# Expert stage of a hybrid decoder layer: chunks of one row in place of four

## The chip, the cores and the metric

The kernel runs on one core of a Trainium2 chip. The metric is the device time of one execution in microseconds, as the median of several runs. The engines are TensorE (PE, with its weight loads as PEld), VectorE (DVE), ScalarE (ACT), GpSimd (POOL) and SyncE (SP), each with a program of its own in order; they wait for each other through semaphores. Sixteen DMA engines move the data.

## The reference, cut to what matters

A decoder layer for 256 tokens of width 1024: a token mixer (attention and convolution), then a retrieval of experts. The change touches only the second part. For each token 8 heads pick 16 experts each out of 16384, and each expert is one neuron with a row of `u` and a row of `v`:

```python
def token_block(args):
    hc, ec, wc = args                       # 128 tokens, 128 experts each
    act = jax.nn.gelu(jnp.einsum('cd,ced->ce', hc, u[ec]))
    coef = (act.astype(jnp.float32) * wc).astype(hc.dtype)
    return jnp.einsum('ce,ced->cd', coef, v[ec])
```

`ec` comes from top-16 lists over two sets of 128 scores per head, combined to 256 candidates and cut to 16 again; `wc` is the softmax of their scores.

## The kernel before

**Rows.** The tokens stand on the 128 partitions, in two token tiles. A "row" in this kernel is one gather for a whole token tile: for expert number e of each of the 128 tokens, GpSimd's indirect DMA (L501) brings that token's own row of `u` and `v` side by side, 2 x 1024 floats, 1 MB in all. There are 2 x 128 = 256 such rows, numbered n. The table `row_places` gives each a buffer: 12 of them up to row 83, 16 from row 84 (`LATE`) on, named in the profile by the tensors they lie in (qk, pair, ring, hT, arena, spare). Row n goes out once the row that had its buffer has been used (`p_row_used`), and once its indices are there (`v_idx`).

**Chunks and units.** Four rows are a chunk c (`CH`), 32 chunks a token tile, 64 in all. Four chunks, 16 rows, are a unit k: one head's experts. What is done with a row:
- VectorE multiplies its `u` half with the normed tokens `h2` and sums over 1024 (`expert_dots`, L1367), which gives `dot`.
- ScalarE takes the gelu of `dot` (`coefficients`, L994), VectorE multiplies it with the weight (L1371), which gives `cf`, and ScalarE makes a diagonal matrix of `cf` by scaling the identity (L997, one copy per row).
- TensorE multiplies the diagonal with the `v` half, 2 x 512 columns, and adds it up in PSUM (`expert_chunk`, L762; four matmul records per row in the trace). Its last matmul releases the row.

The gelu and the product at L1371 are taken once per chunk, for four rows together. The last three chunks are the exception (`LAST = 3`): there each row is a share of its own, with a gelu and a product each. The functions `shares_of` and `shares_done` make the shares and count them for the semaphores `a_gl` and `v_cf`.

**What stands around it.** The order on each engine is written out by hand. VectorE's program interleaves the chunks with the retrieval of later units: `retrieve(k, 0)` picks the top 16 of the two score sets, part 1 those of the candidates, part 2 decodes them into indices (L1338, `v_idx`). After the dots of chunk 4k+1, 4k+2 and 4k+3 come the three parts for unit k+2. At the start the order is tighter: `first_unit()`, chunk 0, `token_norms(1)` (norms of the second token tile), `retrieve(1, 0)`, chunk 1, `retrieve(1, 1)`, `retrieve(1, 2)`, chunk 2, `retrieve(2, 0)`, `retrieve(2, 1)`, chunk 3, `retrieve(2, 2)`. So row 16, the first of unit 1, waits for what VectorE does after chunk 1.

TensorE's program runs the query projection and the scores of the experts' keys (L528, L789, L774; 22 steps) between the chunks, from chunk 0 to chunk 16. ScalarE's program has `coefficients(0)`, then the second tile's norms (L963, L970), the copies of query and scores out of PSUM (L1013, L1002, L977), then `coefficients(1)` and so on; one exp of a unit's weights with a table load before and after it (L983, L986) stands in each unit.

Of the kernel before, what the change touches and what calls it, by code (L numbers as in the profile page):

```python
# [91 lines left out]
WQ_ORDER = [m for m, ts in STEPS if TT - 1 in ts]  # L92
EARLY = 7
DEEP = 4
LAST = 3


C_BADA, C_GPM, C_GOM, C_GPF, C_GOF, C_CB, C_LG, C_LB, C_CW = 0, 48, 56, 64, 72, 80, 88, 96, 104
# [56 lines left out]
def shares_of(c):  # L155

    return [(s, s + 1) for s in range(CH)] if c >= TT * CPT - LAST else [(0, CH)]


def shares_done(c):  # L160

    return c + (CH - 1) * max(0, c - (TT * CPT - LAST))

# [1389 lines left out]
```

How the kernel before makes its waits and increments, by code:

```python
    def link(self, ins):  # L176
        self.eng.wait_ge(self.sem, self.add(ins))
# [206 lines left out]
        @block.sync  # L384
# [15 lines left out]
            def load(n):  # L400
                if PRIOR[n] >= 0:
                    sp.wait_ge(ring_used, used(PRIOR[n]))
                if n == T_OUT:
                    sp.wait_ge(v_mx, 2 * NU)
                if n == T_OUT + 4:
                    sp.wait_ge(p_o, GROUPS * TT)
                if n == T_WQ + 5:
                    sp.wait_ge(ring_used, T_WQ)
                sp.dma_start(tile_at[SLOT[n]], a["w_stream"][n]).then_inc(ring_in[SLOT[n]], 16)
            for n in range(RING, T_REV):
                load(n)
            sp.wait_ge(a_rev, 1)
            sp.dma_start(rev_dram, revsb[:, 0:REV].unsqueeze(1).broadcast_to((HEADS, COPIES, REV))
                         ).then_inc(rev_out, 16)
            for n in range(T_REV, TILES):
                load(n)
                i = n - T_W1 - 2
                if i == 0:
                    sp.wait_ge(ada_used, 48)
                if 0 <= i < 8:
                    ls = slice(i * CMP_L // 8, (i + 1) * CMP_L // 8)
                    sp.dma_start(w1[:, ls, :], a["w1k"][:, ls, :]).then_inc(w1_in, 16)
            for t in range(TT):
                for hf in range(2):
                    sp.wait_ge(v_out, 2 * t + hf + 1)
                    sp.dma_start(out[t * P:(t + 1) * P, hf * 512:(hf + 1) * 512],
                                 x[:, t, hf * 512:(hf + 1) * 512]).then_inc(o_done, 16)
            sp.wait_ge(o_done, 32 * TT)
```

## Time and profile before

| | |
|---|---|
| median of 3 runs | 1092.74 us (1092.47 to 1096.87) |
| the profiled execution | 1091.43 us, of which the span of the trace is 1089.7 us |
| PE busy | 953.8 us, 88% of the span |
| DVE busy | 730.2 us, 67% |
| POOL busy | 331.0 us, 30% |
| ACT busy | 285.9 us, 26% |
| moved by DMA | 363.48 MB, mean 334 GB/s |
| gathers (L501) | 256 rows of 1 MB, first issued at 408 us, last landed at 1078.85 us |
| chain that ended last | PE 51%, DMA 37%, DVE 5% |

The expert stage fills the span from 408 us to the end, and up to about 622 us other matmuls run between its chunks. A busy share over the span mixes the token mixer with this stage. So the stage has to be read from stretches of its own: the slices of the page show what each fortieth of the span moved, the busy time by stretch cuts finer, and the timelines show single instructions, with the idle time before each and what ended it.

### The profile page before, as it was taken

What the parts mean: (1) busy time and instruction counts of PE and PEld (TensorE: products, weight loads), DVE (VectorE), ACT (ScalarE), POOL (GpSimd) and SP (SyncE); (2) the same over time, 40 slices, a digit from 0 to 9 for tenths busy, and PEclk for the clock granted to TensorE, in tenths of its full rate; (3) what the DMA queues carried; (4) which work ended last, traced back from release to release, by engine and by line L of the source; (5) the groups of instructions that cost most, each with busy time, mean ns of one, the idle gap of its engine ahead of it and who ended that gap; (6) DMA issues with size and microseconds to landing.
All of it is one profiled execution on the core that took longest, in us unless ns stands there. A gap on an engine that the chain in (4) does not pass through costs nothing.

```text
span 1089.7 us, 11009 instructions
## 1 busy us (share of the span) xinstructions
PE 953.8 (88%) x3311; PEld 570.6 (52%) x3311; DVE 730.2 (67%) x1918; ACT 285.9 (26%) x784; POOL 331.0 (30%) x324
## 2 busy tenths in 40 slices
PE   5999999999999998899989987677878788678787
PEld 4888888877644674555545532232333333233232
DVE  6699898724456145788657667677677668668554
ACT  2111122225456122232313122122132112212222
POOL 0101003011000003344434474544545544444330
PEclk9999999999999999999999999998889989989899
DMA  9967649886100709899999999999999999999994
GB/s 363 403 255 229 253 155 352 334 300 129 64 20 6 285 1 382 361 412 420 422 422 422 422 423 422 423 423 422 424 423 423 424 422 423 424 422 423 423 423 166
DMA packets 63560, 363.48 MB, mean 334 GB/s; under 512 B 7515, under 2 KB 8171, under 8 KB 30476
## 3 DMA queue, kind: packets, MB, share of 16 engines
q0 software_dynamic: 43136, 292.59, 66.0%
q1 hardware_dynamic: 20364, 70.18, 17.5%
q8 instruction: 27, 0.44, 0.2%
q14 instruction: 33, 0.27, 0.1%
HBM read 361.15 MB, written 1.59 MB: 333 GB/s over the span
## 4 chain that ended last, share of the span: by engine, by line
PE 51%; DMA 37%; DVE 5%; POOL 2%; SPq 2%; ACT 2%; issue 2%; POOLq 0%; ACTq 0%; DVEq 0%
DMA arena<-in_peer_uv,idx 31%; PE pb L528 18%; PE pb L762 16%; DMA ring<-in_peer_uv,idx 4%; PE pb L679 2%; PE pb L692 2%; PE pb L649 2%; PE pb L702 2%; DVE arena L1367 2%; DMA arena<-in_w_ada 2%; PE pb L559 1%; PE pb L789 1%; POOL arena L501 1%; PE pb L743 1%; PE pb L662 1%
## 5 line engine op out<-in xcount | busy, mean ns | idle before, releaser
L762 PE MATMUL pb<-arena,sig 128*128 128x512 f32 x416 | 195.1, 621 | 28.2 <-ACT sig L997 28.2
L762 PE MATMUL pb<-ring,sig 128*128 128x512 f32 x260 | 130.0, 637 | 47.0 <-ACT sig L997 47.0
L528 PE MATMUL pb<-hT,ring 128*128 128x256 f32 x752 | 162.8, 379 | 0.5 <-ACT arena L852 0.5
L1367 DVE CUSTOM_DVE_ANT_0 arena<-arena,sig 128x1024 f32<-128x1024 f32 x104 | 125.0, 1224 | 53.8 <-DMA arena<-in_peer_uv,idx 53.4
L528 PEld LDWEIGHTS pb<-hT,ring 128*128 128x128 f32 x752 | 142.7, 190 | 21.1 <-ACT arena L852 1.7
L501 POOL DMA_INDIRECT arena<-in_peer_uv,idx x104 | 121.7, 1170 | 104.2 <-PE pb L762 85.6
L762 PEld LDWEIGHTS pb<-arena,sig 128*128 128x128 f32 x416 | 81.2, 198 | 136.3 <-issue 136.2
L994 ACT ACTIVATE gl<-dot 128x4 f32<-128x4 f32 (+1 forms) x73 | 15.0, 205 | 440.1 <-DVE dot L1367 399.4
L1367 DVE CUSTOM_DVE_ANT_0 ring<-ring,sig 128x1024 f32<-128x1024 f32 x65 | 79.5, 1226 | 48.2 <-DMA ring<-in_peer_uv,idx 47.6
L762 PEld LDWEIGHTS pb<-ring,sig 128*128 128x128 f32 x260 | 49.9, 199 | 116.1 <-issue 115.9
L501 POOL DMA_INDIRECT ring<-in_peer_uv,idx x65 | 73.0, 1122 | 120.9 <-PE pb L762 102.5
L762 PE MATMUL pb<-qk,sig 128*128 128x512 f32 x160 | 83.8, 663 | 28.3 <-ACT sig L997 28.2
L1124 DVE SCALAR_TENSOR_TENSOR y<-arena,cols,y x240 | 95.2, 478 | 0.0
L997 ACT ACTIVATE sig<-ident,cf 128x128 f32<-128x128 f32 x256 | 82.7, 390 | 16.8 <-DVE cf L1371 16.6
L501 POOL DMA_INDIRECT qk<-in_peer_uv,idx x40 | 45.4, 1134 | 134.0 <-PE pb L762 78.0
L1367 DVE CUSTOM_DVE_ANT_0 qk<-qk,sig 128x1024 f32<-128x1024 f32 x40 | 49.3, 1232 | 30.5 <-DMA qk<-in_peer_uv,idx 29.9
L762 PEld LDWEIGHTS pb<-qk,sig 128*128 128x128 f32 x160 | 31.8, 208 | 70.5 <-issue 70.5
L454 POOL DMA_DIRECT2D arena<-in_w_ada x32 | 17.1, 540 | 167.9 <-DVE modst L1073 130.2
L1215 DVE CUSTOM_DVE_ANT_0 pair<-pb,arena 128x128 f32<-128x128 f32 (+1 forms) x64 | 20.3, 355 | 37.2 <-PE pb L649 34.8
L1073 DVE CUSTOM_DVE_ANT_0 arena<-arena,sc 128x1024 f32<-128x1024 f32 x32 | 37.9, 1222 | 9.8 <-DMA arena<-in_w_ada 9.2
L762 PE MATMUL pb<-hT,sig 128*128 128x512 f32 x72 | 38.0, 656 | 0.3 <-ACT sig L997 0.3
L762 PE MATMUL pb<-pair,sig 128*128 128x512 f32 x72 | 37.6, 648 | 0.0
(274 smaller groups left out, 1273.0 us busy)
## 6 DMA issues: line engine op xcount, KB each, us to landing
ring<-in_w_stream SPq DMA_DIRECT2D x85, 512.0 KB, 7.1
arena<-in_w_ada POOLq DMA_DIRECT2D x32, 512.0 KB, 11.5
arena<-in_w_ada SPq DMA_DIRECT2D x12, 512.0 KB, 13.3
arena<-in_w1k SPq DMA_DIRECT2D x8, 512.0 KB, 9.1
arena<-in_w_stream SPq DMA_DIRECT2D x8, 512.0 KB, 6.7
spare<-in_w_stream SPq DMA_DIRECT2D x6, 512.0 KB, 7.6
sig<-in_w_ada SPq DMA_DIRECT2D x4, 512.0 KB, 15.3
arena<-in_w1v POOLq DMA_DIRECT2D x1, 2048.0 KB, 8.1
```

The lines of the kernel that those rows point to most:

```text
L501: nc.gpsimd.indirect_dma_start(out=rowat[PLACE[n]], out_offset=None, in_=a["peer_uv"], in_offset=bass.IndirectOffsetOnAxis(ap=idx[:, c, e: ...
L528: last = mm(pb[:, bank, 0:SEQ], w[:, k * P:(k + 1) * P], src[:, k, :], start=(k == 0), stop=(k == DT - 1))
L649: mm(pb[:, n % 2, 0:2 * keys], qT[0:DQK, h, tt * P:(tt + 1) * P], kT[0:DQK, g, 1:3, 0:keys], start=True, stop=True).then_inc(p_s, 1)
L679: last = mm(o, V[:, kb, (b * GROUPS + g) * DV:(b * GROUPS + g + 1) * DV], PT[:, gi % 2, b * (tt + 1) + kb, :], start=False, stop=((b, kb) ...
L692: last = mm(pb[:, MERGE_BANK[q], side * P:(side + 1) * P], tile_at[SLOT[tile]][:, k * P:(k + 1) * P], hT[:, k, t * P:(t + 1) * P], start=( ...
L702: last = mm(pb[:, 4, 0:SEQ], ring[:, SLOT[T_CO + j], k * P:(k + 1) * P], y[:, k, :], start=(k == 0), stop=(k == DT - 1))
L762: last = mm(pb[:, 4 + 2 * t + hf, :], diag[:, c % DEEP, e, :], rowat[PLACE[n]][:, D + hf * 512:D + (hf + 1) * 512], start=(i == 0 and e == ...
L997: fn(diag[:, b, s, :], ident[:, :], ACT.Copy, scale=cf[:, b, s:s + 1]).then_inc(a_dg, 1)
L1073: V_.tensor_tensor_reduce(out=w[:, s, :], in0=w[:, s, :], in1=cact, scale=1.0, scalar=0.0, op0=ALU.mult, op1=ALU.add, accum_out=modst[:, s ...
L1124: ins = V_.scalar_tensor_tensor(out=y[:, j, :], in0=upad[:, j, k:k + SEQ], scalar=w, in1=y[:, j, :], op0=ALU.mult, op1=ALU.add)
L1215: V_.tensor_tensor_reduce(out=S[:, n % 4, b, 0:keys], in0=pb[:, n % 2, b * keys:(b + 1) * keys], in1=tb[:, h, SEQ - keys:SEQ], scale=-SCAL ...
L1367: V_.tensor_tensor_reduce(out=u, in0=u, in1=h2[:, c // CPT, :], scale=1.0, scalar=0.0, op0=ALU.mult, op1=ALU.add, accum_out=dot[:, c % DEE ...
```

## The change

One number is changed. All 64 chunks fall under the branch that only the last three took.

```diff
-LAST = 3
+LAST = 64
```

The two functions that read it are, in both kernels:

```python
def shares_of(c):
    return [(s, s + 1) for s in range(CH)] if c >= TT * CPT - LAST else [(0, CH)]

def shares_done(c):
    return c + (CH - 1) * max(0, c - (TT * CPT - LAST))
```

What it does to the programs: VectorE has 183 products at L1371 more (3 in each of 61 chunks), ScalarE 183 gelus more, the number of dots, of diagonal copies and of matmuls is unchanged. The programs of TensorE, GpSimd and SyncE keep their instructions and order.

VectorE at chunk 1, before. The ISA rows are the dots of rows 4 to 7 and the reading of their sums (each pair is one dot); `cf` is the coefficient, `i16f` the first step of `retrieve(1, 1)`:

```order
L1367 ISA ring,dot<-ring,sig 128x1024 [waits row_in4,v_chain]
L1367 ISA dot 128x1
L1367 ISA hT,dot<-hT,sig 128x1024 [waits row_in5]
L1367 ISA dot 128x1
L1367 ISA arena,dot<-arena,sig 128x1024 [waits row_in6]
L1367 ISA dot 128x1
L1367 ISA arena,dot<-arena,sig 128x1024 [waits row_in7]
L1367 ISA dot 128x1
L1371 TENSOR_TENSOR cf<-gl,wgt 128x4 [waits a_gl]
```

and after, from the second instruction of the chunk on:

```order
L1367 ISA dot 128x1
L1371 TENSOR_TENSOR cf<-gl,wgt 128x1 [waits a_gl]
L1367 ISA hT,dot<-hT,sig 128x1024 [waits row_in5]
L1367 ISA dot 128x1
L1371 TENSOR_TENSOR cf<-gl,wgt 128x1 [waits a_gl]
L1367 ISA arena,dot<-arena,sig 128x1024 [waits row_in6]
L1367 ISA dot 128x1
L1371 TENSOR_TENSOR cf<-gl,wgt 128x1 [waits a_gl]
L1367 ISA arena,dot<-arena,sig 128x1024 [waits row_in7]
L1367 ISA dot 128x1
L1371 TENSOR_TENSOR cf<-gl,wgt 128x1 [waits a_gl]
L1321 CAST i16f<-i 128x32
```

The product of each row, which waits for ScalarE's gelu (`a_gl`), has moved between the dots; the retrieval comes behind the fourth.

ScalarE at chunk 0, before; `gl` is the gelu, `sig<-ident,cf` the diagonal copy, and L1025 begins the norms of the second token tile:

```order
L994 ACTIVATE gl<-dot 128x4 [waits v_dot]
L997 ACTIVATE sig<-ident,cf 128x128 [waits v_cf]
L997 ACTIVATE sig<-ident,cf 128x128 x3
L1025 ACT_TABLE_LOAD
L1025 ACTIVATE turned<-eps 128x1
L963 ACTIVATE y,ss<-pb 128x1024 [waits ring_used]
```

and after:

```order
L994 ACTIVATE gl<-dot 128x1 [waits v_dot]
L997 ACTIVATE sig<-ident,cf 128x128 [waits v_cf]
L994 ACTIVATE gl<-dot 128x1 [waits v_dot]
L997 ACTIVATE sig<-ident,cf 128x128 [waits v_cf]
L994 ACTIVATE gl<-dot 128x1 [waits v_dot]
L997 ACTIVATE sig<-ident,cf 128x128 [waits v_cf]
L994 ACTIVATE gl<-dot 128x1 [waits v_dot]
L997 ACTIVATE sig<-ident,cf 128x128 [waits v_cf]
L1025 ACT_TABLE_LOAD
L1025 ACTIVATE turned<-eps 128x1
L963 ACTIVATE y,ss<-pb 128x1024 [waits ring_used]
```

Of the four diagonal copies that stood behind the only gelu, one is left behind the last gelu.

## Rows read from the trace of the kernel before

**Rows 1.** page, slices of the span: GB/s in each fortieth

```profile
GB/s 363 403 255 229 253 155 352 334 300 129 64 20 6 285 1 382 361 412 420 422 422 422 422 423 422 423 423 422 424 423 423 424 422 423 424 422 423 423 423 166
```

**Rows 2.** busy by stretch: length, PE, PEld, DVE, ACT, POOL, PEclk, DMA share, GB/s

```profile
430.00:435.00 5.00, 2.86 (x7) 1.83 (x8) 3.27 (x4) 2.81 (x8) 0.00 (x0) 0.59 1.03 431
436.00:457.00 21.00, 18.57 (x86) 11.72 (x86) 13.68 (x43) 5.78 (x17) 5.87 (x4) 0.96 1.01 419
457.00:461.00 4.00, 4.00 (x21) 2.56 (x20) 3.93 (x8) 0.00 (x0) 2.75 (x2) 1.00 0.27 62
461.00:468.00 7.00, 4.99 (x16) 2.44 (x15) 6.49 (x29) 4.63 (x10) 4.50 (x5) 1.00 0.94 349
468.00:540.00 72.00, 71.92 (x252) 41.98 (x251) 53.98 (x137) 17.29 (x53) 34.30 (x30) 1.00 1.01 422
540.00:1078.85 538.85, 438.81 (x999) 195.12 (x998) 370.59 (x921) 129.68 (x350) 241.99 (x207) 0.93 1.00 417
```

**Rows 3.** timeline of GpSimd: start, us, what, [idle before, releaser]

```profile
457.95 1.89 POOL L501 DMA_INDIRECT ring<-in_peer_uv,idx  x1 [12.92 <-DVE idx L1338]
...
476.57 0.94 POOL L501 DMA_INDIRECT qk<-in_peer_uv,idx  x1 [3.58 <-PE pb L762]
```

**Rows 4.** timeline of VectorE, chunk 1 to start of chunk 2

```profile
440.70 1.22 DVE L1367 CUSTOM_DVE_ANT_0 ring<-ring,sig 128x1024 f32<-128x1024 f32 x1
...
451.84 0.16 DVE L1371 TENSOR_TENSOR cf<-gl,wgt 128x4 f32<-128x4 f32 x1 [6.47 <-ACT gl L994]
...
457.50 0.17 DVE L1338 SCALAR_TENSOR_TENSOR idx<-e 128x16 int32<-128x16 f32 x1
...
457.80 1.22 DVE L1367 CUSTOM_DVE_ANT_0 arena<-arena,sig 128x1024 f32<-128x1024 f32 x1
```

**Rows 5.** timeline of ScalarE, copies of chunk 0 and gelu of chunk 1

```profile
427.80 1.28 ACT L997 ACTIVATE sig<-ident,cf 128x128 f32<-128x128 f32 x4 [0.23 <-issue]
...
451.61 0.20 ACT L994 ACTIVATE gl<-dot 128x4 f32<-128x4 f32 x1
```

**Rows 6.** timeline of VectorE where two chunks of the steady part meet

```profile
807.05 1.22 DVE L1367 CUSTOM_DVE_ANT_0 arena<-arena,sig 128x1024 f32<-128x1024 f32 x1
...
808.19 1.22 DVE L1367 CUSTOM_DVE_ANT_0 arena<-arena,sig 128x1024 f32<-128x1024 f32 x1
...
809.75 0.16 DVE L1371 TENSOR_TENSOR cf<-gl,wgt 128x4 f32<-128x4 f32 x1 [0.33 <-ACT gl L994]
809.83 1.22 DVE L1367 CUSTOM_DVE_ANT_0 ring<-ring,sig 128x1024 f32<-128x1024 f32 x1
```

**Rows 7.** timeline of VectorE and ScalarE, a row of the last chunks

```profile
1059.12 1.23 DVE L1367 CUSTOM_DVE_ANT_0 qk<-qk,sig 128x1024 f32<-128x1024 f32 x1 [0.81 <-DMA qk<-in_peer_uv,idx]
...
1060.62 0.16 DVE L1371 TENSOR_TENSOR cf<-gl,wgt 128x1 f32<-128x1 f32 x1 [0.27 <-ACT gl L994]
...
1060.81 0.40 ACT L997 ACTIVATE sig<-ident,cf 128x128 f32<-128x128 f32 x1 [0.23 <-DVE cf L1371]
...
1061.60 1.22 DVE L1367 CUSTOM_DVE_ANT_0 qk<-qk,sig 128x1024 f32<-128x1024 f32 x1 [0.82 <-DMA qk<-in_peer_uv,idx]
```

**Rows 8.** timeline of TensorE, products with gathered rows

```profile
463.49 7.10 PE L762 MATMUL pb<-arena,sig 128*128 128x512 f32 x16 [2.01 <-ACT sig L997]
...
474.35 1.95 PE L762 MATMUL pb<-qk,sig 128*128 128x512 f32 x4
...
568.25 3.75 PE L762 MATMUL pb<-qk,sig 128*128 128x512 f32 x4 [3.56 <-ACT sig L997]
...
1078.64 1.96 PE L762 MATMUL pb<-arena,sig 128*128 128x512 f32 x4 [0.51 <-ACT sig L997]
```

**Rows 9.** groups by form, 540 to 1080 us: gelus of whole chunks

```profile
L994 ACT ACTIVATE gl<-dot 128x4 f32<-128x4 f32 x51 | 10.5, 205 | 365.3 <-DVE dot L1367 324.6 <-PE pb L762 40.7
```

**Rows 10.** waits, 540 to 1079 us: us in total, times, longest

```profile
DVE arena L1367 <- DMA arena<-in_peer_uv,idx: 50.3, 48, 2.5
...
DVE ring L1367 <- DMA ring<-in_peer_uv,idx: 40.2, 41, 2.5
```

## The prediction

> **What bounds the kernel now.** I read the slices of the page first: what the DMA engines move per slice. From the nineteenth slice to the last but one it stands at 420 to 424 GB/s without a dip [rows 1]. The only part of the expert stage that differs is its beginning, so I cut that finer with busy time by stretch [rows 2]. The reader is to see five stretches there: 419 GB/s up to 457 us, 62 GB/s from 457 to 461, 349 GB/s up to 468, then 422 and 417 GB/s to the landing of the last row. In the long stretch from 540 us the DMA share is 1.00 while VectorE is busy 370.59 of 538.85 us and TensorE 438.81. So from the first gather to the last landing the stage is a transfer of 256 rows of 1 MB, and only two things move its end: DMA time with nothing queued, and what follows the last landing.
>
> The hole at 457 to 461 us has its cause in the timeline of GpSimd [rows 3]: the first 16 rows are out, and the seventeenth (row 16) goes out at 457.95, after 12.92 us in which GpSimd waited for VectorE's indices of the second unit. VectorE's timeline says why they are late [rows 4]: the four dot products of chunk 1 begin at 440.70 and are back to back, then VectorE stands 6.47 us (from 445.37) for ScalarE's gelu, starts the coefficients at 451.84, retrieves, and writes the indices at 457.50. ScalarE could not give that gelu before 451.61 [rows 5]: ahead of it in its queue stand the second token tile's norms and the query and score copies, which wait for TensorE.
>
> **The change, part by part.** TensorE's and GpSimd's instructions and their order stay as they are. VectorE gets three more coefficient products per chunk, and each one stands, with its wait for ScalarE, between two dot products. ScalarE gets three more gelus per chunk.
>
> *Price of one round trip.* In a chunk of the steady part [rows 6] the last dot starts at 808.19, the product of coefficients at 809.75, the next dot at 809.83: 1.64 us from dot to dot with a trip between, where the dots without one start 1.14 us apart (807.05 to 808.19). The last three chunks already run row by row, which shows the form itself [rows 7]: dot at 1059.12, product at 1060.62, which is 1.50 us, and with the same 0.08 us to the next start 1.58. So a trip costs between 0.44 and 0.50 us of VectorE; I take 0.50, from the row where a dot waits right behind it. ScalarE's one copy behind the gelu (0.40 us) is over long before the next dot is.
>
> *Start of the stage: the term that counts.* Two edits meet.
> First, chunk 0. ScalarE's four diagonal copies behind its only gelu take 1.28 us from 427.80 [rows 5]; after the change three of them are made while rows still land, and one of 0.40 us is left [rows 7]. ScalarE comes free 1.28 - 0.40 = 0.88 us earlier, and with it the chain of norms, query copies and TensorE products that ends in the gelu at 451.61, which moves to 450.73. If that chain is partly held by something else, the gain is less, down to 0.
> Second, chunk 1. Today its four dots lie in the shadow of VectorE's wait for ScalarE: done at 445.4, six microseconds before the gelu. After the change the dot of its second row may not start before the first row's coefficient is made. Three dots leave the shadow and come behind ScalarE's release: from the first row's product, 3 x 1.64 = 4.92 us to the fourth's. Retrieval of the second unit follows that. Net: 4.92 - 0.88 = +4.04 us for the indices, so row 16 is issued at about 462.0 in place of 457.95. With 1.58 per row and the gain of 0.88 it is 3.9, with no gain at all 4.9.
> The DMA engines have emptied their queue at 457 us in both kernels, since the rows in flight are the same 16. So the hole grows by those 4.0 us. Who waits: GpSimd, and behind it every later transfer.
>
> *Does anything give the 4 us back, or add to them?* Rows 20 to 31 are released by chunks 2 to 4 on TensorE. Chunk 2's dots start at 457.80 + 4.0 = 461.8, its first product at 463.4, its last at 468.3, so TensorE starts the chunk at about 464.1 (463.49 now, [rows 8]) and is fed one row each 1.64 us, a little faster than the 1.78 us that a row costs it (a quarter of the 7.10 us of a whole chunk, [rows 8]). Chunk 3 starts on VectorE after two parts of retrieval (5.9 us, as from 451.92 to 457.80, [rows 4]), at 474.2, and its first row is ready for TensorE at 476.3; today TensorE starts it at 474.35. It ends 2.0 us later than now, and the row that now goes out at 476.57 goes out at 478.6 [rows 3]. That is a delay of 2.0 against a stream that is itself 4.0 late, so the queue is deeper there than now, and today it did not run dry (422 GB/s from 468 on, [rows 2]). After that TensorE leads again. From there the stage is a DMA stream shifted by 4.0 us, with none of it to be made up at 422 GB/s.
>
> *The steady part.* 51 chunks of the old form run from 540 us on [rows 9]; three trips more in each are 51 x 3 x 0.50 = 76.5 us of VectorE. Its waits for landing rows in the same stretch are 50.3 us for one group of buffers and 40.2 for the next, 90.5 in only two of six [rows 10]. So the trips fit into idle time; cover left is at least 14 us, and more by the other groups. If a trip cost more than 0.59 us on VectorE, these two groups' cover would be used up. Priced at nothing. A row's coefficient now comes up to three landings earlier, so slots come free earlier; that too is priced at nothing, since issue is not what the DMA engines lack (share 1.00).
>
> *The end.* Already row by row in both kernels: 0.
>
> **Sum.** 1091.43 (the profiled execution) + 4.0 = 1095.4. The median of the runs, 1092.74, lies 1.31 above that execution; on that basis the forecast is 1092.74 + 4.0 = **1096.7 us**. Its own range is 1095 to 1098.5, from 3.9 and 4.9 and about 1 us between medians. A change under 0.5% (5.5 us) can hardly be told from none by measuring this kernel.
>
> **Rivals.**
> *A second hole (slower).* TensorE stands from the end of the query column of chunk 1 to 464.1, about 3.7 us where it now stands 2.01 [rows 8]. After a stand of 3.56 us its granted clock was at the lower level: the four matmuls of a row took 3.75 us in place of some 1.9 [rows 8]. If the same happens here, one or two rows of chunk 2 are released up to 3.6 us later (two rows by 1.8), and rows 22 and 23 with them; the place that decides is the row now issued at 471 to 476 us. From a lateness of more than the 2.0 us of extra depth the queue runs dry again. That adds up to 3.5 us: 1100. For it: the stands grow at just this place. Against: those few microseconds have a queue of four new rows before them.
> *The hole is absorbed (no change, 1092.7).* If the indices were not what row 16 waits for after all, or ScalarE's earlier release is worth more than 0.88 because TensorE's products move with it into a higher clock, the hole stays. TensorE's first matmuls of chunk 0 run at the lower level (granted clock 0.59 at 430 to 435 us, [rows 2]), so up to 2 us could come from there.
> *TensorE falls behind.* Rows now come singly, with a stand between them. At the tail that is already so: 0.51 us of stand before a row, and the row takes 1.96 us, the upper level [rows 8]. If instead two rows in three were at the lower level (four matmuls 3.44 us), a row would take 2.87 on the mean against 2.48 per landing (1059.12 to 1061.60, [rows 7]); 204 rows after 540 us x 0.39 = 80 us, so 1173. It decides from a mean of 2.48. The Trainium skill, "TensorE: Matmul & The Clock Gate", section "A second HAM failure mode: psum-queue depth-cycling", says that frequent small idles between groups of matmuls can make the clock swing and cost throughput; by that rule this rival would be the case, and the tail speaks against it, as its fully split rows stay at the upper level.
> *VectorE becomes the bound (slower).* A unit of 16 rows costs 16 x 1.64 = 26.2 and three parts of retrieval, 3 x 2.94 = 8.8 [rows 4], some 35 to 35.7 with the weights' sum, against 16 x 2.48 = 39.7. It decides from a trip of 0.75. At 0.85, thirteen units are 1.6 us late each: 1092.7 + 21 = 1114.
> *A gain.* Only if work after the last landing shrank or the stream had unused room; neither is in the rows. At most some 6 us, 1086.
>
> **How the numbers follow.** Forecast 0.72; second hole 0.13; absorbed 0.09; TensorE behind 0.02; VectorE the bound 0.02; gain 0.02. The range takes the forecast, the absorbed case and the second hole: 1092.5 to 1100. Faster by over 0.5%: 0.02. Slower by over 0.5% (above 1098.2): the second hole and the two bounds, 0.17, and 0.05 of the forecast's upper end: 0.22. The rest, 0.76, within 0.5%.
>
> **What would show it.** Round trips of 1.6 us between dots that don't wait for landings; the gelu of chunk 1's first row at 450.7; its fourth coefficient at 455.9; row 16 issued at 462.0; the hole of the DMA engines four microseconds longer and 422 GB/s behind it to the end; VectorE's waits for landings in the steady part down by some 70 us, with no hole. Wrong it is if row 16 goes out before 460, if a second stretch under 400 GB/s stands after 468 us, or if VectorE never waits for a landing in some unit.

## The result and the profile after

| | before | changed |
|---|---|---|
| median of 22 runs each | 1092.7 us | 1096.1 us |
| lowest to highest | 1091.3 to 1096.87 | 1093.45 to 1101.97 |
| profiled execution: span | 1089.7 us | 1092.0 us |

The ratio is 1.0026, with a 95% interval of 1.0017 to 1.0036: about 2.8 us slower, 1.9 to 3.9; the two medians lie 3.4 us apart. The forecast was 1096.7, with +4.0 us, and the measured time lies in its range. How the 4.0 us were put together held less well, and that is what the rest is about.

The slices of the changed kernel, GB/s, to be held against [rows 1]:

```profile
GB/s 364 404 249 222 261 155 337 328 313 122 64 31 3 287 1 374 366 406 420 421 423 422 423 422 422 423 422 422 424 423 422 423 422 422 425 423 422 423 423 155
```

The busy time by stretch, with the same columns as [rows 2]:

```profile
430.00:435.00 5.00, 2.33 (x9) 1.38 (x10) 2.74 (x4) 2.81 (x8) 0.89 (x1) 1.00 1.02 428
436.00:457.00 21.00, 18.57 (x88) 11.82 (x87) 12.00 (x41) 7.19 (x22) 4.37 (x4) 1.00 1.01 422
457.00:461.00 4.00, 2.26 (x18) 1.83 (x16) 3.76 (x10) 0.00 (x0) 0.55 (x1) 1.00 0.58 227
461.00:468.00 7.00, 5.45 (x7) 2.36 (x8) 5.89 (x22) 3.28 (x9) 5.78 (x5) 0.55 0.76 274
468.00:540.00 72.00, 72.00 (x253) 42.16 (x252) 58.29 (x171) 26.56 (x82) 30.70 (x30) 1.00 1.01 420
540.00:1081.00 541.00, 443.39 (x1002) 191.00 (x1001) 394.16 (x1075) 175.78 (x501) 226.53 (x208) 0.94 1.00 417
```

The stage is still one stream at 417 to 422 GB/s with a hole near 460 us, now 227 and 274 GB/s in the two stretches of the hole in place of 62 and 349. From 468 us on the rates are the same to within 2 GB/s, with VectorE 394.16 us busy in place of 370.59. So far it is the picture that was forecast. But the stretches are cut from the start of the span, and the whole expert stage begins 1.53 us later in this execution. GpSimd's timeline, before the change and after it, where the first row of each is row 0:

```profile
408.06 1.00 POOL L501 DMA_INDIRECT qk<-in_peer_uv,idx  x1 [53.80 <-DVE idx L1388]
```

```profile
409.59 1.01 POOL L501 DMA_INDIRECT qk<-in_peer_uv,idx  x1 [53.80 <-DVE idx L1388]
...
460.45 1.88 POOL L501 DMA_INDIRECT ring<-in_peer_uv,idx  x1 [19.00 <-DVE idx L1338]
...
478.27 0.93 POOL L501 DMA_INDIRECT qk<-in_peer_uv,idx  x1 [3.85 <-PE pb L762]
```

No instruction ahead of row 0 is different, and over all the profiles of this study row 0 goes out between 407.67 and 410.06 us; the 1.53 us are not the change's. Every time that follows is therefore counted from the issue of row 0 in its own profile. Row 16 goes out 50.86 us after row 0, where it was 49.89: the indices come 0.97 us later, not 4.0. The dot of the last row starts at 671.65 in place of 670.79, 0.86 us later, and what follows it is the same 10.8 us. The profiled executions are 2.34 us apart (1093.77 and 1091.43 us), of which 1.53 lie ahead of row 0; the changed kernel's is the second fastest of its 22, 2.3 us under their median. So this profile shows less than a third of the measured 2.8 us.

Where do the 0.86 us stand? In the hole, and at the very end. The 20 us from 42 us after row 0, before and after:

```profile
450.06:470.06 20.00, 16.44 (x55) 8.51 (x54) 17.26 (x57) 6.56 (x17) 8.52 (x7) 1.00 0.83 324
```

```profile
451.59:471.59 20.00, 16.71 (x45) 8.05 (x44) 17.76 (x60) 6.98 (x18) 7.99 (x7) 0.83 0.84 322
```

and the last 12 us up to the dot of the last row, before and after:

```profile
1066.85:1078.85 12.00, 11.14 (x26) 4.53 (x25) 6.64 (x15) 3.02 (x10) 0.00 (x0) 1.00 0.42 177
```

```profile
1069.24:1081.24 12.00, 9.48 (x21) 3.33 (x20) 6.70 (x15) 3.03 (x10) 0.00 (x0) 1.00 0.36 151
```

Against a stream of 422 GB/s the hole has grown by 20 x 2/422 = 0.1 us. In the last 12 us less was moved, at a DMA share of 0.36 in place of 0.42, so the stream ran out more slowly: 12 x 26/422 = 0.7 us. The later issue of row 16 by 0.97 us hardly reached the transfers in this execution; the end of the stream did the rest.

Why was row 16 late by 0.97 and not by 4.0 us? VectorE at chunk 1 of the changed kernel, for [rows 4]:

```profile
441.23 1.23 DVE L1367 CUSTOM_DVE_ANT_0 ring<-ring,sig 128x1024 f32<-128x1024 f32 x1
...
449.63 0.16 DVE L1371 TENSOR_TENSOR cf<-gl,wgt 128x1 f32<-128x1 f32 x1 [7.17 <-ACT gl L994]
449.70 1.22 DVE L1367 CUSTOM_DVE_ANT_0 hT<-hT,sig 128x1024 f32<-128x1024 f32 x1
...
451.20 0.16 DVE L1371 TENSOR_TENSOR cf<-gl,wgt 128x1 f32<-128x1 f32 x1 [0.27 <-ACT gl L994]
...
452.77 0.16 DVE L1371 TENSOR_TENSOR cf<-gl,wgt 128x1 f32<-128x1 f32 x1 [0.27 <-ACT gl L994]
...
454.34 0.16 DVE L1371 TENSOR_TENSOR cf<-gl,wgt 128x1 f32<-128x1 f32 x1 [0.27 <-ACT gl L994]
...
460.01 0.18 DVE L1338 SCALAR_TENSOR_TENSOR idx<-e 128x16 int32<-128x16 f32 x1
```

The mechanism stands there as forecast. The dot of row 4 (441.23) is done in the shadow of the wait; the three others stand behind ScalarE's release, 1.57 us apart, and the fourth coefficient follows the first by 4.71 us (449.63 to 454.34), where 4.92 had been worked out. Then comes the retrieval, and the indices at 460.01. But the first coefficient is far too early: ScalarE's release of chunk 1, for [rows 5], stands at

```profile
429.20 0.40 ACT L997 ACTIVATE sig<-ident,cf 128x128 f32<-128x128 f32 x1 [0.23 <-issue]
...
449.40 0.19 ACT L994 ACTIVATE gl<-dot 128x1 f32<-128x1 f32 x1
```

449.40 - 409.59 = 39.81 us after row 0, where it was 43.55 (451.61 - 408.06). It moved by 3.74 us. Of these, 0.88 are the earlier release that was forecast, and 0.13 come from row 3, whose dot starts that much earlier after row 0 in this execution (17.90 for 18.03 us). TensorE has the rest. First the kernel before the change, then the changed one:

```profile
432.14 1.22 PE L774 MATMUL pb<-qk 128*128 128x128 f32 x4 [4.64 <-ACT qk L1013]
433.15 3.62 PE L762 MATMUL pb<-qk,sig 128*128 128x512 f32 x4
```

```profile
432.67 0.71 PE L774 MATMUL pb<-qk 128*128 128x128 f32 x4 [3.64 <-ACT qk L1013]
433.21 1.88 PE L762 MATMUL pb<-qk,sig 128*128 128x512 f32 x4
...
462.55 10.05 PE L762 MATMUL pb<-arena,sig 128*128 128x512 f32 x16 [3.29 <-ACT sig L997]
...
476.12 1.88 PE L762 MATMUL pb<-qk,sig 128*128 128x512 f32 x4
```

The four products of scores took 1.22 us and row 0's four matmuls 3.62; after the change 0.71 and 1.88. Before, TensorE had stood for 4.64 us and worked at its lower level (granted clock 0.59 at 430 to 435 us, 1.2 GHz); after, it had stood for 3.64 us and worked at the upper one (1.00, 2.4 GHz). That is 3.74 - 0.88 - 0.13 = 2.73 us more of head start. Against it, chunk 2 now starts after a stand of 3.29 us at the lower level and takes 10.05 us where it took 7.10, and its slower releases did no harm: row 24 goes out at 478.27, 68.68 after row 0 (68.51 before). The Trainium skill, "TensorE: Matmul & The Clock Gate", section "What's actually happening", says that the lower level is the state at rest and activity lifts it. The profile of chunk 0 alone, below, agrees: behind a stand the four matmuls of row 0 took 3.09 us, and those of the next row 1.88.

Last the steady part, the waits from 540 to 1082 us for [rows 10]:

```profile
DVE ring L1367 <- DMA ring<-in_peer_uv,idx: 25.0, 30, 2.1
DVE arena L1367 <- DMA arena<-in_peer_uv,idx: 19.3, 25, 1.5
```

VectorE's waits for landings in these two groups went from 90.5 to 44.3 us, and in all six groups from 138.9 to 73.2. The round trips were paid from them, as forecast.

### The profile page after: what moved, and what is told of

It is laid out like the page before. It is cut to its first block, busy times and chain, and to the rows that moved or that the text cites. A ratio compares the mean times of both kernels' runs of the same rounds, so it can differ in the third digit from the quotient of the medians.

```text
span 1092.0 us, 11375 instructions
## 1 busy us (share of the span) xinstructions
PE 957.0 (88%) x3311; PEld 565.9 (52%) x3311; DVE 756.1 (69%) x2101; ACT 341.9 (31%) x967; POOL 310.2 (28%) x324
## 4 chain that ended last, share of the span: by engine, by line
PE 51%; DMA 36%; DVE 5%; ACT 2%; SPq 2%; issue 2%; POOL 1%; POOLq 0%; DVEq 0%; ACTq 0%
DMA qk<-in_peer_uv,idx 19%; PE pb L528 19%; PE pb L762 16%; DMA ring<-in_peer_uv,idx 8%; DMA arena<-in_peer_uv,idx 6%; PE pb L679 2%; PE pb L692 2%; PE pb L649 2%; PE pb L702 2%; DMA arena<-in_w_ada 2%; PE pb L789 2%; PE pb L743 1%; DMA arena<-in_w1k 1%; DVE qk L1367 1%; PE pb L662 1%
## 5 line engine op out<-in xcount | busy, mean ns | idle before, releaser
L762 PE MATMUL pb<-arena,sig 128*128 128x512 f32 x416 | 208.7, 651 | 41.9 <-ACT sig L997 41.9
L994 ACT ACTIVATE gl<-dot 128x1 f32<-128x1 f32 x256 | 51.9, 203 | 371.5 <-DVE dot L1367 369.4
L762 PEld LDWEIGHTS pb<-arena,sig 128*128 128x128 f32 x416 | 84.0, 207 | 160.2 <-issue 159.8
L762 PE MATMUL pb<-ring,sig 128*128 128x512 f32 x260 | 126.3, 617 | 30.5 <-ACT sig L997 30.5
L501 POOL DMA_INDIRECT arena<-in_peer_uv,idx x104 | 113.2, 1089 | 136.9 <-PE pb L762 121.7
L997 ACT ACTIVATE sig<-ident,cf 128x128 f32<-128x128 f32 x256 | 102.9, 402 | 58.3 <-DVE cf L1371 57.4
L1371 DVE TENSOR_TENSOR cf<-gl,wgt 128x1 f32<-128x1 f32 x256 | 41.1, 161 | 84.9 <-ACT gl L994 84.6
L501 POOL DMA_INDIRECT ring<-in_peer_uv,idx x65 | 68.3, 1052 | 109.1 <-PE pb L762 87.2
L501 POOL DMA_INDIRECT qk<-in_peer_uv,idx x40 | 42.7, 1067 | 132.9 <-PE pb L762 76.4
L918 ACT ACTIVATE pair<-pair,nm 128x128 f32<-128x128 f32 (+1 forms) x64 | 28.6, 447 | 32.5 <-DVE nm L1215 32.4
```

The lines of the kernel that those rows point to most:

```text
L501: nc.gpsimd.indirect_dma_start(out=rowat[PLACE[n]], out_offset=None, in_=a["peer_uv"], in_offset=bass.IndirectOffsetOnAxis(ap=idx[:, c, e: ...
L762: last = mm(pb[:, 4 + 2 * t + hf, :], diag[:, c % DEEP, e, :], rowat[PLACE[n]][:, D + hf * 512:D + (hf + 1) * 512], start=(i == 0 and e == ...
L918: fn(S[:, n % 4, b, 0:keys], S[:, n % 4, b, 0:keys], ACT.Exp, scale=-1.0, bias=nm[:, n % 2, b:b + 1], accum_out=Z[:, n % 2, b:b + 1]).then ...
L994: fn(gl[:, b, lo:hi], dot[:, b, lo:hi], ACT.Gelu_apprx_tanh).then_inc(a_gl, 1)
L997: fn(diag[:, b, s, :], ident[:, :], ACT.Copy, scale=cf[:, b, s:s + 1]).then_inc(a_dg, 1)
L1371: V_.tensor_tensor(cf[:, c % DEEP, lo:hi], gl[:, c % DEEP, lo:hi], wgt[:, c, lo:hi], ALU.mult).then_inc(v_cf, 1)
```

## The experiments

Each was timed against the kernel before on the same chip. That kernel had a median of 1092.25 us beside the four experiments with sets of chunks, 1092.72 beside "indices early", "indices early, rows", the extra products and the load on VectorE, and 1092.88 beside the other four, so the ratios are to be compared and not the medians. The ratios have their 95% interval, and the last three columns are read from one profiled execution of each kernel: the gelu of chunk 1, the issue of row 16 and the dot of row 255, all in us after the issue of row 0.

| kernel | median, us | ratio to before | gelu of chunk 1 | row 16 | last dot |
|---|---|---|---|---|---|
| before | 1092.7 | | 43.55 | 49.89 | 670.79 |
| changed | 1096.1 | 1.0026 (1.0017 to 1.0036) | 39.81 | 50.86 | 671.65 |
| rows everywhere but in chunk 1 | 1093.5 | 1.0008 (0.9997 to 1.0019) | 41.50 | 47.84 | 670.25 |
| rows in chunk 1 alone | 1096.73 | 1.0043 (1.0029 to 1.0056) | 43.90 | 54.95 | 674.22 |
| rows in chunk 0 alone | 1091.55 | 0.9996 (0.9983 to 1.0009) | 41.60 | 47.94 | 669.50 |
| rows from chunk 4 on | 1094.22 | 1.0015 (1.0002 to 1.0027) | 43.85 | 50.18 | 671.78 |
| indices early | 1089.64 | 0.9977 (0.9960 to 0.9993) | 43.16 | 48.46 | 668.21 |
| the same again | 1091.23 | 0.9979 (0.9970 to 0.9989) | 44.52 | 48.23 | 668.87 |
| indices early, rows | 1090.8 | 0.9986 (0.9969 to 1.0004) | 43.57 | 47.27 | 669.23 |
| extra products ahead of chunk 0 | 1090.52 | 0.9984 (0.9965 to 1.0003) | 40.83 | 47.17 | 668.14 |
| indices early, more instructions | 1091.57 | 0.9993 (0.9982 to 1.0004) | 43.73 | 47.43 | 669.39 |
| indices early, rows, release by chunk | 1090.0 | 0.9970 (0.9959 to 0.9982) | 43.21 | 46.92 | 669.64 |
| the best combination | 1089.64 | 0.9966 (0.9953 to 0.9979) | 42.30 | 47.48 | 668.35 |
| load on VectorE | 1146.43 | 1.0492 (1.0448 to 1.0535) | 42.59 | 53.64 | 724.66 |

### Which chunk's rows cost

The number `LAST` becomes a set of chunks:

```diff
-LAST = 3
+SPLIT = [1, 61, 62, 63]
...
-    return [(s, s + 1) for s in range(CH)] if c >= TT * CPT - LAST else [(0, CH)]
+    return [(s, s + 1) for s in range(CH)] if c in SPLIT else [(0, CH)]
...
-    return c + (CH - 1) * max(0, c - (TT * CPT - LAST))
+    return c + (CH - 1) * sum(1 for i in SPLIT if i < c)
```

**Chunk 1 alone.** 

> Only chunk 1 (and the last three, as before) is handled row by row. Theory: the whole of the loss without any of the gain of chunk 0: row 16 is issued 4.7 us later against row 0 than before the change, and the kernel takes 4 to 4.7 us more than before, about 1097.2, which is more than the full change adds. Rival (spread over the stage): within 0.3 us of before.

Measured: 1.0043, that is +4.7 us (3.2 to 6.1). By the ratios, the rows of this one chunk cost at least as much as those of all 61 changed chunks together; the two intervals just overlap. VectorE and GpSimd:

```profile
452.81 0.16 DVE L1371 TENSOR_TENSOR cf<-gl,wgt 128x1 f32<-128x1 f32 x1 [9.78 <-ACT gl L994]
...
457.53 0.16 DVE L1371 TENSOR_TENSOR cf<-gl,wgt 128x1 f32<-128x1 f32 x1 [0.27 <-ACT gl L994]
...
463.19 0.17 DVE L1338 SCALAR_TENSOR_TENSOR idx<-e 128x16 int32<-128x16 f32 x1
```

```profile
408.68 1.01 POOL L501 DMA_INDIRECT qk<-in_peer_uv,idx  x1 [53.79 <-DVE idx L1388]
...
463.63 1.89 POOL L501 DMA_INDIRECT ring<-in_peer_uv,idx  x1 [18.56 <-DVE idx L1338]
```

The wait for the gelu ends at 452.81, the fourth coefficient stands at 457.53, 4.72 us later, and row 16 goes out 54.95 us after row 0, 5.06 later than before. The dot of the last row is 3.43 us later, so about two thirds of row 16's delay reached the end. The term of chunk 1 is shown, in its place and at its size. Row 24 goes out at 75.01 in place of 68.51, and the 20 us after the hole (470.68 to 490.68) moved 415 GB/s, a small further loss.

**All but chunk 1**, with `SPLIT = [0] + list(range(2, 64))`. 

> Every chunk is handled row by row except chunk 1, which keeps its single gelu. Theory (the loss is three dots of chunk 1 that come behind ScalarE's release and push the indices of unit 1): the loss of 3 x 1.58 = 4.7 us is gone and the earlier release of ScalarE after chunk 0 is left, so the indices come 0.9 to 3.7 us earlier than before the change and the kernel is 0.9 to 3 us FASTER than before, about 1090 to 1092. Rival (the loss comes from round trips spread over the whole stage): it stays at about +3 us, 1096. Row 16 is issued some 49 us after row 0 or sooner by the theory.

Measured: 1.0008, +0.9 us (-0.3 to +2.1). Row 16 goes out 47.84 after row 0, as the theory had it. But the last dot is only 0.54 us earlier for 2.05 us at row 16, and the time is not below that of before, as the theory had it. The two stretches from above place the miss: the hole is smaller (358 for 324 GB/s, 1.6 us), and the last 12 us up to the last dot move less (134 for 177 GB/s, 1.2 us). This profile has a second finding: its program is that of the changed kernel up to chunk 0, but TensorE did row 0 at the lower level (3.30 us) after a stand of 3.63 us, and the gelu of chunk 1 came 2.05 us earlier, not 3.74.

**Chunk 0 alone**, with `SPLIT = [0, 61, 62, 63]`. 

> Only chunk 0 (and the last three) is handled row by row. Theory: ScalarE comes free 0.9 us earlier and TensorE's chunk 0 with it; where TensorE then works at the upper level of its clock, 2.9 us more. Gelu of chunk 1 relative to the first gather: 0.9 us earlier at the lower level, 3.7 us at the upper. Kernel 0.9 to 3.5 us faster than before, 1089.5 to 1092. Rival (chunk 0's split is worth nothing, the profiled change only had luck with the clock): no difference, and TensorE's first products of chunk 0 at the lower level as before.

Measured: 0.9996 (0.9983 to 1.0009): a gain cannot be told from none, where 0.9 to 3.5 us had been expected. The profile has the gelu of chunk 1 at 41.60, 1.95 us earlier, between the two cases that were named. Chunk 0 on TensorE began at the lower level and got to the upper one within row 0:

```profile
432.60 1.22 PE L774 MATMUL pb<-qk 128*128 128x128 f32 x4 [3.75 <-ACT qk L1013]
433.62 3.09 PE L762 MATMUL pb<-qk,sig 128*128 128x512 f32 x4
436.55 1.88 PE L762 MATMUL pb<-pair,sig 128*128 128x512 f32 x4
```

**From chunk 4 on**, with `SPLIT = list(range(4, 64))`. 

> Chunks 4 to 63 are handled row by row, chunks 0 to 3 in the old form. 168 round trips more than before, all behind the hole. Theory (they fit into VectorE's waits for landing rows): no difference to before, within 0.5 us, with VectorE's waits for landings about halved. Rival (part of the loss lies in the steady part): +1 to +3 us.

Measured: 1.0015 (1.0002 to 1.0027), +1.6 us (0.2 to 2.9). The start of this kernel is that of before (row 16 at 50.18). So the rows from chunk 4 on are not free, against the theory and against the prediction, though the interval comes near to nothing. Its last dot is 0.99 us later, with the stream's end at 139 for 177 GB/s (1.1 us). Chunk 1's +4.7, chunk 0's -0.4 and these +1.6 add up to 5.9 where the full change shows 2.8 (1.9 to 3.9). The intervals are wide, and the parts need not add: with chunk 0 by rows, TensorE's level there differed from one profile to the next.

### Is it the indices?

The last two parts of unit 1's retrieval are put ahead of chunk 1's dots:

```diff
             retrieve(1, 0)
+            retrieve(1, 1)
+            retrieve(1, 2)
             for c in range(1, TT * CPT):
...
-                if c == 1:
-                    retrieve(1, 1)
-                    retrieve(1, 2)
-                elif c == 2:
+                if c == 2:
```

**Indices early, whole chunks.** 

> The kernel before the change with one move: the last two parts of unit 1's retrieval stand ahead of chunk 1's dots in VectorE's program. Theory (the DMA hole is there because row 16 waits for these indices): the 5.9 us of retrieval and 4.6 us of dots fit between the end of the first part (440.7) and ScalarE's gelu (451.6), so the indices are there at about 446.6, row 16 goes out when row 4 has been used (about 454.5), the hole of 3.3 to 4.6 us is gone, and the kernel takes 3.3 to 4.5 us less, 1088.2 to 1089.5. Rival (the DMA stream makes up for a hole, or something else limits the start): under 1 us.

Measured: 0.9977 (0.9960 to 0.9993), -2.5 us. The last dot is 2.58 us earlier. VectorE, ScalarE and GpSimd of this kernel:

```profile
448.02 0.17 DVE L1338 SCALAR_TENSOR_TENSOR idx<-e 128x16 int32<-128x16 f32 x1
...
448.32 1.23 DVE L1367 CUSTOM_DVE_ANT_0 ring<-ring,sig 128x1024 f32<-128x1024 f32 x1
```

```profile
453.02 0.21 ACT L994 ACTIVATE gl<-dot 128x4 f32<-128x4 f32 x1 [0.94 <-DVE dot L1367]
```

```profile
458.32 1.07 POOL L501 DMA_INDIRECT ring<-in_peer_uv,idx  x1 [14.29 <-PE pb L762]
```

The indices are there at 448.02, and row 16 still goes out only at 458.32, now behind TensorE (14.29 us of wait): its buffer is row 4's, and row 4's dot has moved behind the retrieval to 448.32, so that the gelu of chunk 1 waits 0.94 us for VectorE. The move closes the hole by half. This is the stretch of 20 us from 42 us after row 0, where the kernel before had 324 GB/s:

```profile
451.86:471.86 20.00, 17.85 (x53) 9.24 (x54) 18.96 (x62) 6.35 (x17) 7.44 (x8) 0.91 0.94 376
```

324 and 376 GB/s where a stream without a hole has 422: 20 x (1 - 324/422) = 4.6 us lost before, 2.2 now.

**The same again.** 

> The kernel with the indices early and whole chunks once more, as the yardstick of this group on the same chip. Expected: 2.5 to 3 us less than before, about 1089.6; the stretch from row 63's dot to row 255's within 0.7 us of its first profile (483.5).

Measured: 0.9979 (0.9970 to 0.9989), practically the same ratio. Its stretch from the dot of row 63 to that of row 255 is 484.48 us, where the first profile of this kernel had 483.53: the same kernel differs by 0.95 us, more than the 0.7 expected.

**The same with rows everywhere.** 

> The same move in the changed kernel (all chunks row by row). Theory: the indices no longer wait behind chunk 1's round trips, so the change costs nothing any more: the same time as the move alone, within 1 us, about 1089. Rival (the round trips cost elsewhere too): it keeps the 3 us above the other.

Measured: 0.9986 (0.9969 to 1.0004), about 1 us above the two others, inside the intervals. The 4.7 us of chunk 1 are gone: with the indices early, the change costs little. That is the theory's main point. The last microsecond of it is not shown, as the intervals overlap.

### Is it TensorE's level?

```diff
             query_columns(3)
+            for _ in range(5):
+                mm(pb[:, 4, :], ident[:, :], h2[:, 0, 0:512], start=True, stop=True)
             subkey_scores(2)
```

> The kernel before the change, with five more products on TensorE (their result is overwritten) in the stand before the scores ahead of chunk 0, so that TensorE has no stand of 4.6 us there. Theory (the stand ahead of chunk 0 decides at which clock level chunk 0 runs, and that is worth up to 2.9 us of ScalarE's release): granted clock 1.00 at 430 to 440 us, gelu of chunk 1 some 2.9 us earlier against row 0, kernel about 2.5 us faster than before, 1090. Rival (the clock there is off the path): no difference.

TensorE and ScalarE of this kernel, in the old form of whole chunks (two lines are inserted behind L811, so the gelu of L994 stands at L996 here; TensorE's products are at their old lines):

```profile
428.04 4.46 PE L813 MATMUL pb<-sig,ident 128*128 128x512 f32 x10
432.86 0.71 PE L774 MATMUL pb<-qk 128*128 128x128 f32 x4 [0.36 <-ACT qk L1015]
433.41 1.88 PE L762 MATMUL pb<-qk,sig 128*128 128x512 f32 x4
```

```profile
449.60 0.20 ACT L996 ACTIVATE gl<-dot 128x4 f32<-128x4 f32 x1
```

The extra products fill the stand, chunk 0 runs at the upper level (1.88 us), and the gelu of chunk 1 comes at 449.60 - 408.77 = 40.83, 2.72 us earlier than before the change, although the four products of scores start at the same 24.09 us after row 0 (24.08 before). Row 16 is 2.72 us earlier too, and the last dot 2.65. So TensorE's level in chunk 0 is on the path, and worth 2.7 us of the hole. The time, 0.9984 (0.9965 to 1.0003), agrees with it but does not show it by itself.

What does the changed kernel do when that level is not given? The kernel of the next section is the changed one up to chunk 7 (its lines are moved by one to three), and its profile answers. GpSimd, TensorE and ScalarE:

```profile
410.06 1.00 POOL L502 DMA_INDIRECT qk<-in_peer_uv,idx  x1 [53.81 <-DVE idx L1391]
...
463.70 1.89 POOL L502 DMA_INDIRECT ring<-in_peer_uv,idx  x1 [18.87 <-DVE idx L1339]
```

```profile
434.23 1.18 PE L775 MATMUL pb<-qk 128*128 128x128 f32 x4 [4.74 <-ACT qk L1014]
435.20 3.14 PE L763 MATMUL pb<-qk,sig 128*128 128x512 f32 x4
```

```profile
452.65 0.19 ACT L995 ACTIVATE gl<-dot 128x1 f32<-128x1 f32 x1
```

Row 3 came 1.0 us later after row 0 here, TensorE stood 4.74 us and began at the lower level, and the gelu of chunk 1 came only 0.96 us earlier than before the change (42.59). Row 16 goes out at 463.70 - 410.06 = 53.64, 3.75 us later than before, and the 20 us from 42 us after row 0 moved 271 GB/s. So of two executions of the same order of instructions one has row 16 late by 0.97 us and the other by 3.75; both are 4.71 us less the head start, 3.74 and 0.96. With the 2.05 and 1.95 us of the two other kernels that have chunk 0 by rows and the indices in their old place, the four head starts have a mean of 2.2 us. By that estimate row 16 would be 2.5 us late on the mean, which would fit a median of +2.8; how the level falls in the runs that were only timed is not recorded.

### Is VectorE's cover as large as thought?

One more operation ahead of each dot from chunk 8 on, in the changed kernel:

```diff
+                        if c >= 8:
+                            V_.tensor_tensor(extra[:, :], h2[:, c // CPT, 0:512], h2[:, c // CPT, 512:512 + 512], ALU.add)
                         V_.tensor_tensor_reduce(out=u, in0=u, in1=h2[:, c // CPT, :], scale=1.0,
```

> The changed kernel with an operation of 0.69 us more on VectorE ahead of each dot from chunk 8 on. Its cover in the steady part is 39.7 us of transfer per 16 rows against 16 x 1.58 + 9.5 = 34.7 us. Theory: with 16 x 0.65 = 10.4 us more the sum is 45.1, so VectorE is the bound by 5.4 us per unit over the 12 units that carry retrieval: +60 us or so, about 1156, and the DMA engines fall below 400 GB/s. Rival (the cover is much larger than that, since VectorE still waits for landings): under 20 us.

Measured: 1.0492, +53.7 us against the kernel before. Two stretches and two of the added operations:

```profile
600.00:700.00 100.00, 79.92 (x188) 34.91 (x188) 88.39 (x224) 29.80 (x88) 55.72 (x41) 0.95 1.01 422
800.00:900.00 100.00, 75.42 (x143) 29.70 (x142) 86.22 (x216) 30.48 (x82) 47.46 (x35) 0.86 0.91 359
```

```profile
770.72 0.69 DVE L1369 TENSOR_TENSOR extra<-sig 128x512 f32<-128x512 f32 x1
...
772.90 0.69 DVE L1369 TENSOR_TENSOR extra<-sig 128x512 f32<-128x512 f32 x1
```

From one row to the next it is now 2.18 us (770.72 to 772.90), so 16 rows (34.9 us) and the 9.5 of retrieval and weights' sum (35.7 - 26.2 in the prediction) take 44.4 us against 39.7 of transfer, 4.7 more; over the 12 units with retrieval 56 us. VectorE falls behind while the buffers still hold rows: up to 700 us the stream runs at 422 GB/s, between 800 and 900 at 359. By the same sum the changed kernel has 16 x 1.575 + 9.5 = 34.7 us, a cover of 5 us per unit. This kernel loses what the sum says, so the cover is about as large as thought.

### What costs in the steady part?

Three kernels with the indices early. The first adds about as many small instructions as the rows do (378 on the two engines; the rows add 366), with whole chunks and no round trip:

```diff
+                    for i in range(3 if c >= 4 else 0):
+                        fn(spin[:, i:i + 1], eps[:, :], ACT.Copy)
...
+                        if s < hi - 1 and c >= 4:
+                            V_.tensor_copy(spin[:, 4 + s:5 + s], eps[:, :])
```

> The kernel with the indices early and whole chunks, and from chunk 4 on three tiny operations more per chunk on ScalarE and three on VectorE (a column of one element, results unused): as many instructions as the handling by rows adds, but no round trip between dots and no earlier release. It asks where the 1 to 2 us come from that the handling by rows still costs behind the start. Theory A (the number of instructions, with their fetches over the same DMA engines): the stretch from row 63's dot to row 255's takes 484.8 us in place of 484.0 and the kernel 1 to 1.5 us more than with the early indices alone, about 1091. Theory B (round trips or releases row by row): no difference to the early indices alone, about 1089.6.

Measured: 0.9993 (0.9982 to 1.0004), by the ratio 1.5 us above the indices alone on the same chip (0.9979), by the medians 0.3. The second holds the releases back until a chunk is used:

```diff
-                    g.wait_ge(p_row_used, BEFORE[n][1] + 1)
+                    g.wait_ge(p_row_used, BEFORE[n][1] + 1 if n < 84 else (BEFORE[n][1] // CH + 1) * CH)
```

> The kernel with the indices early and all chunks handled row by row, but from row 84 on GpSimd issues a gather only when the whole chunk that holds the buffer's last row has been used, so the buffers come free by chunks as with whole chunks. Theory B1 (more rows in flight at once, as row-wise release allows, make each row land later): the 1 us is gone, 1089.6, as with the early indices alone. Theory B2 (the round trips or the instructions): it stays at about 1090.8.

Measured: 0.9970 (0.9959 to 0.9982), no more than the indices alone. By its time theory B1 would hold; by its profile it does not, since its stretch from the dot of row 63 to that of row 255 is 484.58 us, as with rows elsewhere (484.47, 485.36, 484.98 and 484.56 in the four others), and the kernel with more instructions has 484.47. But the whole-chunk kernels spread over 483.12 to 484.61 in the same stretch. The two measures contradict each other at a size of 1 us.

The place of the loss can be told, though not its cause. In the last 12 us up to the last dot, the kernels with rows in most chunks move 134 to 151 GB/s, the one with more instructions 139, chunk 0 alone 139, and the other whole-chunk kernels 154 to 190 (177 before). In the last 5 of these us all are at 23 to 28 GB/s, a DMA share of 0.05 to 0.07, which is about one of sixteen engines. The order follows the instruction packets that each page lists for queue q14: 33 in the kernel before and four other whole-chunk kernels (156 to 190 GB/s at the end), 34 in chunk 0 alone and the best combination (139 and 154), 35 or 36 in all with rows and in the one with more instructions (134 to 151). That speaks for theory A, the fetching of the added instructions by the same DMA engines, but it is an order among single profiles; no run changes the fetches alone, and the time of the kernel released by chunk (135 GB/s at the end, ratio 0.9970) goes against it. The cause stays open.

### The best combination

Chunk 0 by rows, all others whole, the indices early, four extra products:

> What the experiments so far point to, together: indices of unit 1 ahead of chunk 1's dots, chunk 0 row by row and all others whole, four extra products on TensorE in the stand ahead of chunk 0. Theory: row 16 is bound by the release of row 4, which follows the gelu of chunk 1; that gelu comes 3.7 us earlier than in the kernel before (0.9 by chunk 0, 2.8 by the clock), so row 16 goes out some 44.5 us after row 0 and there is no hole left: the kernel takes 4 to 5 us less than before, about 1088. Rival (once the hole is closed the early gelu is worth nothing): the same as the early indices alone, 1089.6.

Measured: 0.9966 (0.9953 to 0.9979), -3.7 us against before, the lowest ratio of all, though its interval meets that of the indices alone. Row 16 goes out at 47.48, not 44.5, because

```profile
451.73 0.20 ACT L996 ACTIVATE gl<-dot 128x4 f32<-128x4 f32 x1 [2.31 <-DVE dot L1369]
```

```profile
452.71 3.42 PE L762 MATMUL pb<-ring,sig 128*128 128x512 f32 x4 [3.61 <-ACT sig L999]
```

the gelu of chunk 1 now waits 2.31 us for VectorE, whose retrieval stands ahead of the dots, and TensorE stands 3.61 us and does row 4 at the lower level (3.42 us). The early release is given back there. Its rival was right in the main: with the hole half closed, the early gelu is worth little more. The 4 to 5 us of the theory are not reached by the ratio's middle, and its interval, 2.3 to 5.1 us, does not decide.

## Why the prediction was right, and where not

**The bound.** A stream at 422 GB/s with one hole that moves the end: shown in its direction. Chunk 1 alone moves row 16 by 5.06 us and the last dot by 3.43; the indices early move the last dot by -2.58; the extra products row 16 by -2.72 and the last dot by -2.65. But the prediction let each microsecond at row 16 lengthen the hole by one, and that did not hold: 0.1 us for 0.97 in the changed kernel.

**Chunk 1, 3 x 1.64 = 4.92 us.** Right in mechanism and size: 4.71 us in the changed kernel, and +4.7 us of time where it stands alone. The trip costs 0.43 us between dots (1.575 - 1.145), the lower of the two ends that were given; 0.50 came from a dot at a chunk's border.

**Chunk 0, the earlier release of 0.88 us.** This is the step that failed. The 0.88 us are there: from the dot of row 3 to the end of the diagonal copies it is 2.11 us (427.49 to 429.60), where it was 2.99. But the prediction carried them through TensorE's products at the level of before. In the profiled execution TensorE was at the upper level, and the gelu of chunk 1 moved by 3.74 us, 2.73 of them TensorE's. The prediction had this in the rival of the absorbed hole, with "up to 2 us", and left it out of the sum. With it, row 16 was at +0.97 in place of +4.04. In the other execution with this start TensorE began at the lower level, and row 16 was at +3.75, near the forecast. So the term is no single number but depends on the level that an execution gets. The runs of the changed kernel reach over 8.5 us, those of before over 5.6, which would fit; only profiles show the level.

**The steady part, priced at nothing.** Undersized. VectorE's cover was rightly judged: its waits for landings took up the round trips, and VectorE becomes the bound only when loaded further. Yet rows from chunk 4 on alone cost +1.6 us (0.2 to 2.9). It is not VectorE's idle time; in the profiles the loss stands in the last 12 us of the stream (0.7 us in the changed kernel, 1.1 with rows from chunk 4 on). What causes it was not found.

**No second hole.** Right. Row 24 was issued 68.68 us after row 0, 0.17 later than before, where 2.0 had been worked out, although chunk 2 ran at the lower level. In the execution with row 16 at +3.75 row 24 was 3.0 us late, and the 20 us behind the hole still moved 420 GB/s.

**TensorE behind its supply.** Did not happen. The granted clock from 540 us on is 0.94, where it was 0.93. The Trainium skill, "TensorE: Matmul & The Clock Gate", section "A second HAM failure mode: psum-queue depth-cycling", tells of a kernel whose frequent small idles made the clock swing and cost throughput; by these two numbers the rows handed over singly did not bring that about here.

**The signs that were named.** The trips (1.57 us) and VectorE's shorter waits (65.7 us less, "some 70" forecast) came. Row 16 went out at 460.45, and the prediction had called itself wrong below 460. Only the later start of the stage kept it above: counted from row 0, it went out 50.86 us after it, which is 458.92 on the time scale of the kernel before.

**The total.** +4.0 was forecast and +2.8 measured. That they are near is in part luck. The head start of chunk 0 was taken too small, by 2.73 us in one profile and by next to nothing in another, a lateness of row 16 was passed on to the end in full, and the end of the stream was priced at nothing. These errors have opposite signs, and the profile of the changed kernel, 0.86 us later at the last row, is not the +2.8 of the median.

## What to carry to other kernels

Where an engine's work is finished in the shadow of another engine's wait, a finer handshake takes it out of the shadow: count the steps that can no longer start ahead, not only the price of each. Before a handshake is refined, look at what stands behind it in the same program; here the order of two retrieval steps mattered as much as the change itself. And when a chain passes through TensorE after a stand, work it out at both clock levels, and do not take one profiled execution for the median.

## What the runs showed of the hardware

- After a stand of 3.64 us ahead of chunk 0 TensorE was at the upper level in one execution (row 0's matmuls 1.88 us). After 3.63 us at the same place, in the kernel with rows everywhere but in chunk 1, it was not (3.30 us), nor after 3.75 and 4.64 us (3.09 and 3.62 us), nor after 3.29 us ahead of chunk 2. With the indices early, 2.24 us of stand ahead of row 4 were enough for the lower level (3.54 us). The length of the stand alone does not order these cases.
- The stream of landings has small delays of its own: in the kernel before, most rows land 2.48 us apart, but six times between row 84 and row 255 a landing comes some 0.9 us or more late and the later ones do not make it up. Two of the six lie between 796 and 824 us, where the output of the first token tile is written (L428, issued at 803.41 us); around the others the bytes moved per microsecond stay the same.
- The start of the expert stage wandered by 2.4 us between profiles of kernels that are alike up to there, more than most effects of this study, and row 3's dot by 1.1 us against row 0. Counting from the issue of row 0 made them readable.
